# Interleaving the input RMSNorm/transpose stage of a hybrid attention and retention block with the first pass of its retention state

## The chip, the cores and the metric

The kernel runs on the eight cores of one Trainium2 chip. Each core takes half of one of four sequences: 4096 tokens of its own (x_main) and the 4096 tokens before them (x_prev, zeros on the cores with a first half). There is no communication between cores. The time is that of the slowest core, in microseconds (us), from device timestamps.

## The reference

A decoder block with two token mixers that read one normalised input, and an MLP:

```python
xn = rmsnorm(x, norm1_g)                      # x: (4, 8192, 1024) float32
qa, ka, va, qr, kr, vr, gr, gate_a, gate_b = split(xn @ w_in)   # w_in: 1024 x 12800
o_a = dilated_attention(rmsnorm(qa), rmsnorm(ka), va)           # 3 groups of 4 heads
o_r = retention(qr, kr, vr)                   # 4 heads, key 256, value 512
#   state = state * g**128 + (k * zeta)^T v   per chunk of 128 tokens
o_r = groupnorm(o_r) * silu(gr)
y = sigmoid(gate_a) * (o_a @ w_proj_a) + sigmoid(gate_b) * (o_r @ w_proj_b)
x = x + y @ w_out
x = x + relu(rmsnorm(x, norm2_g) @ w_up)**2 @ w_down
```

For a core with a second half, retention needs the state that the 4096 tokens before leave behind. It is accumulated in a stage of its own, R0, from the keys and values of x_prev (w_in columns 5632 to 8703, in the code C_KR on).

## The kernel before

**Program order.** The kernel writes its operations into one list per engine through a small helper class (`Prog`): `P.op` appends to the list of pe, act, dve or pool, `P.dma` to that of the SP queue or, with queue="pool", of POOL. Each engine works its list strictly in order. Before an operation the helper puts waits on semaphores, found from the `Buf` objects it reads and writes: a reader waits for the last writers, a writer for the last writers and all readers. This holds for two DMAs that write the same Buf too: the second waits until the first has landed. `P.barrier` makes every engine wait for all others and for all DMAs.

**Preparation.** SP loads small constants, five of them into one Buf (B_const). POOL casts all weights from float32 to bfloat16 in HBM, 20 DMAs in all: w_in in 8 pieces of 128 whole rows, then w_proj_a, w_proj_b (2), w_out, w_up (4), w_down (4). They begin at once and run beside what follows.

**Stage X.** 16 groups of 4 tiles of 128 tokens, first 8 groups of x_prev and then 8 of x_main. A tile is loaded into one of three slots (xin), and `norm_T` makes ACT square and sum it, take Ln and Exp for the factor, DVE scale it into xnb (one of two; SCALAR_TENSOR_TENSOR, "STT" below), PE transpose it in eight 128x128 pieces into one PSUM bank, and ACT or DVE in turn copy it to stg (one of two, 512 tokens). After four tiles SP stores stg to xnT_d in HBM (1 MB). Since SP works in order, the loads of the next group are issued behind this store. A barrier follows.

**Stage R0.** S32 (8 banks' worth of float32 state, 128 x 512 each) is set to zero by eight memsets on POOL, wkv (1024 x 3072 bfloat16, in SBUF) is loaded from the cast w_in_b by six DMAs on SP, and 8 tiles of 512 tokens follow. For each, xt (one of two slots) is loaded from xnT_d; 24 groups of eight matmuls (four token blocks by six column groups) make K and V, in PSUM banks 0 to 5 in turn; DVE scales K into Kz (2 TENSOR_SCALAR per group), ACT and DVE in turn copy V into Vr; then for each of eight pieces hc of the state four matmuls go to bank 6 or 7, and DVE adds it to the decayed S32 ("STT" too). A tile has 224 matmuls of 128x512. At the end ACT casts S32 to Sbf, and a barrier follows.

**Later stages** (attention A, retention and projections B1, MLP) are the same in both kernels. They read xnT_d and the cast weights.

The lines of the profile are those of helpers: L19 is a matmul, L23 a transpose, L27 an activation, L31 a copy or cast on ACT, L35 one on DVE, L39 tensor_tensor, L44 tensor_scalar, L49 STT, L53 a memset, L61 any DMA.

Of the kernel before, what the change touches and what calls it, by code (L numbers as in the profile page):

```python
# [6 lines left out]
F32 = mybir.dt.float32  # L7
BF16 = mybir.dt.bfloat16
# [43 lines left out]
def MS(ap, val):  # L52
    return lambda e: e.memset(ap, val)  # L53
# [6 lines left out]
def DMA(out, in_, **kw):  # L60
    return lambda e: e.dma_start(out=out, in_=in_, **kw)  # L61
# [194 lines left out]
def build_nc(debug=False):  # L256
# [13 lines left out]
    w_in = din("w_in", [D, IN_W])  # L270
# [31 lines left out]
    P = Prog(nc)  # L302
# [27 lines left out]
    def finish():  # L330
        P.barrier()
        P.flush()
        return nc
# [24 lines left out]
    GBASE = (G.off + 63) // 64 * 64  # L358
# [13 lines left out]
    P.op("dve", MS(mhalf, -0.5), writes=[B_const])  # L372
    P.op("dve", TS(gq, gq, float(128.0 ** -0.5), None, ALU.mult), reads=[B_const], writes=[B_const])

    WB = {}
    for name, src, dst, rows, nch in (
        ("w_in", w_in, w_in_b, D, 8), ("wa", w_proj_a, wa_b, 512, 1), ("wb", w_proj_b, wb_b, 2048, 2),
        ("wout", w_out, wout_b, D, 1), ("wup", w_up, wup_b, D, 4), ("wdown", w_down, wdown_b, 4096, 4),
    ):
        b = Buf(name)  # L380
        ds = P.dsem("w_" + name)
        step = rows // nch
        for i in range(nch):
            P.dma(DMA(dst[i * step:(i + 1) * step, :], src[i * step:(i + 1) * step, :]), ds, writes=[b], queue="pool")
        WB[name] = b

    evac_rr = [0]
# [15 lines left out]
                 reads=[B_xnb_, B_const], writes=[PB[bank]])  # L403
        evac_copy(dst, pbh[bank][:, 0:1024].rearrange("p (k t) -> p k t", k=8), [PB[bank]], [B_dst])

    C = Carver(GBASE)
    g1bc = C([1, D], F32)
    B_g1 = Buf("g1bc")
    P.dma(DMA(g1bc, norm1_g.partition_broadcast(128)), newds(), writes=[B_g1])
# [7 lines left out]
    xnb = [C([D], BF16) for _ in range(2)]  # L417
    B_xnb = [Buf() for _ in range(2)]
    stg = [C([8, 512], BF16) for _ in range(2)]
    B_stg = [Buf() for _ in range(2)]  # L420
    ds_stg = [P.dsem("stg%d" % i) for i in range(2)]
    XN = [Buf("xnT_d%d" % i) for i in range(16)]
    xnT_v = xnT_d.rearrange("(k p) t -> p k t", p=128)
    for grp in range(16):
        sg = grp % 2
        for sub in range(4):
            tt = grp * 4 + sub
            src = x_prev if tt < 32 else x_main
            r0 = (tt % 32) * 128
            sl = tt % 3  # L430
            P.dma(DMA(xin[sl], src[r0:r0 + 128, :]), ds_xin[sl], writes=[B_xin[sl]])
            norm_T(xin[sl], B_xin[sl], g1bc[:, 0, :], B_g1, junk, B_junk, ssx[tt % 2], B_ssx[tt % 2],
                   xnb[tt % 2], B_xnb[tt % 2], tt % 2, stg[sg][:, :, sub * 128:(sub + 1) * 128], B_stg[sg])
        P.dma(DMA(xnT_v[:, :, grp * 512:(grp + 1) * 512], stg[sg]), ds_stg[sg], reads=[B_stg[sg]], writes=[XN[grp]])
    P.barrier()
    if debug == "X":
        return finish()

    C = Carver(GBASE)
    S32 = C([8, 512], F32)  # L440
    Sbf = C([8, 512], BF16)
    B_S32 = [Buf("S32_%d" % i) for i in range(8)]
    B_Sbf = [Buf("Sbf_%d" % i) for i in range(8)]
    SBASE = (C.off + 63) // 64 * 64
    for hc in range(8):
        P.op("pool", MS(S32[:, hc, :], 0.0), writes=[B_S32[hc]])
    C = Carver(SBASE)
    wkv = C([8, 3072], BF16)
    B_wkv = Buf("wkv")
    ds_wkv = P.dsem("wkv")  # L450
    w_in_v = w_in_b.rearrange("(k p) c -> p k c", p=128)
    for i in range(6):
        P.dma(DMA(wkv[:, :, i * 512:(i + 1) * 512], w_in_v[:, :, C_KR + i * 512:C_KR + (i + 1) * 512]),
              ds_wkv, reads=[WB["w_in"]], writes=[B_wkv])
    xt = [C([8, 512], BF16) for _ in range(2)]
    B_xt = [Buf() for _ in range(2)]
    ds_xt = [P.dsem("r0x%d" % i) for i in range(2)]
    Kz = [C([4, 1024], BF16) for _ in range(2)]
    B_Kz = [Buf() for _ in range(2)]
    Vr = [C([4, 2048], BF16) for _ in range(2)]  # L460
    B_Vr = [Buf() for _ in range(2)]
    mmrr = 0
    for i in range(8):
        s2 = i % 2
        P.dma(DMA(xt[s2], xnT_v[:, :, i * 512:(i + 1) * 512]), ds_xt[s2], reads=[XN[i]], writes=[B_xt[s2]])
        for sub in range(4):
            for cg in range(6):
                bk = mmrr % 6
                mmrr += 1
                for kc in range(8):  # L470
                    P.op("pe", MM(pb[bk], xt[s2][:, kc, sub * 128:(sub + 1) * 128], wkv[:, kc, cg * 512:(cg + 1) * 512],
                                  kc == 0, kc == 7), reads=[B_xt[s2], B_wkv], writes=[PB[bk]])
                if cg < 2:
                    for hh in range(2):
                        h = cg * 2 + hh
                        P.op("dve", TS(Kz[s2][:, sub, h * 256:(h + 1) * 256], pb[bk][:, hh * 256:(hh + 1) * 256],
                                       zeta512[:, sub, h:h + 1], None, ALU.mult),
                             reads=[PB[bk], B_const], writes=[B_Kz[s2]])
                else:
                    evac_copy(Vr[s2][:, sub, (cg - 2) * 512:(cg - 1) * 512], pb[bk], [PB[bk]], [B_Vr[s2]])  # L480
        for hc in range(8):
            h = hc // 2
            bk = 6 + hc % 2
            for sub in range(4):
                P.op("pe", MM(pb[bk], Kz[s2][:, sub, hc * 128:(hc + 1) * 128], Vr[s2][:, sub, h * 512:(h + 1) * 512],
                              sub == 0, sub == 3), reads=[B_Kz[s2], B_Vr[s2]], writes=[PB[bk]])
            P.op("dve", STT(S32[:, hc, :], S32[:, hc, :], _HC["g512"][h], pb[bk], ALU.mult, ALU.add),
                 reads=[PB[bk], B_S32[hc]], writes=[B_S32[hc]])
    for hc in range(8):
        P.op("act", ACP(Sbf[:, hc, :], S32[:, hc, :]), reads=[B_S32[hc]], writes=[B_Sbf[hc]])  # L490
    P.barrier()
# [37 lines left out]
    def a_load_w(j):  # L529
        wsrcs = [w_in_v[:, :, c0:c0 + 1536].rearrange("p k (g j c) -> p k g j c", g=3, j=4)[:, :, :, j, :]  # L530
                 for c0 in (C_QA, C_KA, C_VA)]
        for i3, wsrc in enumerate(wsrcs):
            for kc in range(8):
                P.dma(DMA(W_A[:, i3, kc], wsrc[:, kc]), ds_WA, reads=[WB["w_in"]], writes=[B_WA])
        P.dma(DMA(abias[j % 2], c_abias.rearrange("p (g j) c -> p g j c", g=3)[:, :, j, :]), ds_ab[j % 2], writes=[B_ab[j % 2]])

    def a_load_x(pi):
# [7 lines left out]
    for pi, (j, s) in enumerate(pairs):  # L545
        halo = (s == 1)
        h = s % 2
        X = xs[pi % 2]
# [127 lines left out]
        for step in range(len(units) + SK):  # L676
            if step < len(units):
                front(step)
            if step - SK >= 0:
# [4 lines left out]
              reads=B_sq, writes=[OA[j][s - 2]])  # L684
# [4 lines left out]
    C = Carver(SBASE)  # L689
# [12 lines left out]
    B_wb = [Buf() for _ in range(NW)]  # L702
    ds_wb = [P.dsem("wb%d" % i) for i in range(NW)]
# [62 lines left out]
    for i in range(8 if 'T1' not in KN else 1):  # L766
# [5 lines left out]
              reads=[OA[jj][i // 4] for jj in range(4)], writes=[B_oat[s2]])  # L772
# [52 lines left out]
        for sub in range(4):  # L825
# [4 lines left out]
            for h in range(4):  # L830
                ob = 1 + h
                P.op("pe", MM(pb[ob], pTr[pr][:, h, :], VrB[:, sub, h * 512:(h + 1) * 512], True, False),
                     reads=[B_pTr[pr], B_VrB], writes=[PB[ob]])
                for c in range(2):
                    hc = h * 2 + c
                    P.op("pe", MM(pb[ob], qkT[:, hc, tsl], Sbf[:, hc, :], False, c == 1),
                         reads=[B_qT, B_Sbf[hc]], writes=[PB[ob]])
            for h in range(4):
                ob = 1 + h
                P.op("dve", lambda e, o_=stats[pr][:, h, :], i_=pb[ob]: e.bn_stats(out=o_, in_=i_),  # L840
                     reads=[PB[ob]], writes=[B_st[pr][h]])
                P.op("dve", lambda e, o_=mv[pr][:, h, :], i_=stats[pr][:, h, :]: e.bn_aggr(out=o_, in_=i_),
                     reads=[B_st[pr][h]], writes=[B_st[pr][h]])
            P.op("act", ACTF(rstd[pr], mv[pr][:, :, 1], AF.Ln, bias=epsc, scale=1.0),
                 reads=B_st[pr] + [B_const], writes=[B_rs[pr]])
            P.op("act", ACTF(rstd[pr], rstd[pr], AF.Exp, scale=-0.5), reads=[B_rs[pr]], writes=[B_rs[pr]])
            P.op("dve", STT(nmr[pr], mv[pr][:, :, 0], -1.0, rstd[pr], ALU.mult, ALU.mult),
                 reads=B_st[pr] + [B_rs[pr]], writes=[B_nm[pr]])
            for h in range(4):
                ob = 1 + h  # L850
                P.op("act", ACTF(oh[h], pb[ob], AF.Identity, bias=nmr[pr][:, h:h + 1], scale=rstd[pr][:, h:h + 1]),
                     reads=[PB[ob], B_rs[pr], B_nm[pr]], writes=[B_oh[h]])
            for hc in range(8):
# [3 lines left out]
                     reads=[B_KzB, B_VrB], writes=[PB[sbk]])  # L857
# [157 lines left out]
```

How the kernel before makes its waits and increments, by code:

```python
            def body(eng):  # L189
                for waits, fn, signaling, ds in self.ops[ename]:
                    for w in waits:
                        if w[0] == "eng":
                            eng.wait_ge(esem[w[1]], sig[w[1]][w[2]])
                        else:
                            eng.wait_ge(w[1].sem, w[2])
                    if fn is None:
                        continue
                    ins = fn(eng)
                    if ds is not None:
                        ins.then_inc(ds.sem, 16)
                    elif signaling:
                        ins.then_inc(esem[ename], 1)
```

## Time and profile before

| | us |
|---|---|
| median of 3 runs | 6271.29 (6260.05 to 6332.37) |
| the profiled execution | 6262.58 |
| its span, slowest core (core 0) | 6260.7 |
| spans of all cores | 6206.7 to 6260.7 |

| engine | busy us | share |
|---|---|---|
| PE matmul | 4036.4 | 64% |
| ACT | 1706.4 | 27% |
| DVE | 1595.9 | 25% |
| POOL | 554.3 | 9% |

The shares are averages over stages with different limits. X ends at about 818 us, R0 at 1263, A at 2600, B1 at 4820. "Idle before" in a row is the time in which the engine stood still before this instruction, and behind the arrow is what ended it. SPq rows are DMA issues of the SP queue; their time is that of issuing, not of the transfer. The granted clock is TensorE's, as a share of full speed.

### The profile page before, as it was taken

The numbers are of one execution on the slowest core, as the hardware profiler recorded it, in microseconds if no ns is written. First come the engines' busy times: TensorE is split into PE (matmuls) and PEld (weight loads), VectorE is DVE, ScalarE is ACT, GpSimd is POOL, SyncE is SP. The second block draws the span as 40 slices with busy tenths as digits, with TensorE's granted clock in tenths as the row PEclk, the third lists the DMA queues.
The fourth block names the chain that finished last, engine by engine and source line by source line (L and its number), as shares of the span: only waits on it lengthen the run. The fifth ranks groups of instructions, "written<-read, shape, count | busy, mean of one in ns | idle before, by whom it ended". The sixth has DMA issues, their size and how long they took to land.

```text
span 6260.7 us, 84392 instructions; the slowest of 8 cores (6206.7 to 6260.7 us)
## 1 busy us (share of the span) xinstructions
PE 4036.4 (64%) x23928; PEld 2198.2 (35%) x24248; DVE 1595.9 (25%) x2554; ACT 1706.4 (27%) x3478; POOL 554.3 (9%) x736
## 2 busy tenths in 40 slices
PE   0001159947676767587777777777766577767677
PEld 0000124434444445233333333333332344544445
DVE  0002223315555555522322223121322000000000
ACT  0012310025454544350413324041422111121111
POOL 0000000000000000010101011010101112222122
PEclk9999999979898988888888888889888788888888
DMA  9994320020303030224242332424143200000000
GB/s 108 135 137 121 121 88 21 14 99 5 103 5 103 5 103 5 90 75 139 74 138 78 108 125 68 139 74 150 55 132 107 85 28 28 14 28 28 27 28 21
DMA packets 359320, 470.92 MB, mean 75 GB/s; under 512 B 52208, under 2 KB 310000, under 8 KB 356976
## 3 DMA queue, kind: packets, MB, share of 16 engines
q1 hardware_dynamic: 356784, 415.17, 20.8%
q0 software_dynamic: 2080, 50.33, 6.7%
q8 instruction: 205, 3.36, 0.2%
q14 instruction: 251, 2.06, 0.1%
HBM read 461.28 MB, written 104.86 MB: 90 GB/s over the span
## 4 chain that ended last, share of the span: by engine, by line
PE 56%; DMA 17%; DVE 9%; ACT 7%; issue 6%; another core or an unknown queue 2%; SPq 1%; POOL 1%; POOLq 0%; DVEq 0%; ACTq 0%
PE pb L19 54%; ACT arena L27 6%; DMA arena<-w_in_b 6%; DVE arena L49 4%; DMA arena<-x_prev 3%; PE pb L23 2%; DVE arena L39 2%; DMA arena<-out 2%; ACT arena L31 1%; DMA arena<-xnT_d 1%; DVE arena L57 1%; DMA out<-arena 1%; SPq L61 1%; DVE arena L840 1%
## 5 line engine op out<-in xcount | busy, mean ns | idle before, releaser
L19 PE MATMUL pb<-arena 128*128 128x512 bf16 (+2 forms) x22392 | 3856.4, 329 | 1009.3 <-DVE arena L49 244.9
L19 PEld LDWEIGHTS pb<-arena 128*128 128x128 bf16 x22712 | 2056.7, 106 | 2796.4 <-issue 1386.6
L39 DVE TENSOR_TENSOR arena<-pb,arena 128x256 f32<-128x256 f32 (+2 forms) x992 | 518.3, 566 | 2125.3 <-PE pb L19 2123.4
L23 PE MATMUL pb<-arena 128*128 128x128 bf16 x1536 | 193.0, 297 | 1208.0 <-DVE arena L49 1084.0
L39 POOL TENSOR_TENSOR arena<-arena 128x256 bf16<-128x256 bf16 (+1 forms) x704 | 540.1, 770 | 4863.9 <-ACT arena L27 2448.3
L27 ACT ACTIVATE arena<-arena 128x256 bf16<-128x256 f32 (+4 forms) x952 | 459.4, 485 | 1323.1 <-DMA arena<-out 692.1
L27 ACT ACTIVATE arena<-pb 128x256 bf16<-128x256 f32 (+1 forms) x984 | 476.2, 486 | 1101.3 <-PE pb L19 891.0
L23 PEld LDWEIGHTS pb<-arena 128*128 128x128 bf16 x1536 | 144.1, 133 | 1258.7 <-issue 1258.5
L31 ACT CAST arena<-pb 128x512 bf16<-128x512 f32 (+1 forms) x252 | 146.1, 580 | 1516.7 <-PE pb L19 1516.4
L27 ACT ACTIVATE arena<-pb,arena 128x128 f32<-128x128 bf16 (+2 forms) x856 | 422.5, 568 | 146.6 <-PE pb L19 73.8
L49 DVE SCALAR_TENSOR_TENSOR arena<-arena 128x1024 bf16<-128x1024 f32 (+1 forms) x128 | 132.3, 1034 | 873.7 <-ACT arena L27 873.7
L49 DVE SCALAR_TENSOR_TENSOR arena<-pb,arena 128x512 bf16<-128x512 f32 x216 | 214.5, 993 | 382.6 <-ACT arena L27 361.6
L35 DVE CAST arena<-pb 128x512 bf16<-128x512 f32 x188 | 130.0, 691 | 601.2 <-PE pb L19 584.2
L49 DVE SCALAR_TENSOR_TENSOR arena<-arena,pb 128x512 f32<-128x512 f32 x320 | 209.5, 684 | 48.9 <-PE pb L19 46.6
L44 DVE TENSOR_SCALAR arena<-pb,arena 128x256 bf16<-128x256 f32 (+1 forms) x256 | 92.1, 411 | 249.8 <-PE pb L23 144.3
L31 ACT CAST arena<-arena 128x512 bf16<-128x512 f32 x264 | 141.1, 631 | 6.6 <-DVE arena L49 6.6
L840 DVE BATCH_NORM_STATS2 arena<-pb 128x6 f32<-128x512 f32 x128 | 89.4, 699 | 136.3 <-PE pb L19 135.4
L27 ACT ACT_TABLE_LOAD x26 | 33.4, 1283 | 271.5 <-DMA arena<-x_prev 191.5
L35 DVE COPY arena<-pb 128x256 f32<-128x256 f32 (+1 forms) x176 | 86.9, 494 | 68.8 <-PE pb L23 60.7
L57 DVE RECIPROCAL arena<-arena 128x2048 f32<-128x2048 f32 x8 | 103.6, 12953 | 0.8
L31 ACT COPY arena<-pb 128x1024 bf16<-128x1024 bf16 x48 | 48.6, 1012 | 152.9 <-PE pb L23 152.9
L35 DVE CAST arena<-arena 128x128 bf16<-128x128 f32 x2 | 0.4, 224 | 156.9 <-DMA arena<-c_zeta 156.9
(16 smaller groups left out, 74.6 us busy)
## 6 DMA issues: line engine op xcount, KB each, us to landing
arena<-w_in_b SPq DMA_DIRECT2D x134, 1024.0 KB, 5.4
arena<-xnT_d SPq DMA_DIRECT2D x12, 4096.0 KB, 15.1
arena<-wb_b SPq DMA_DIRECT2D x32, 1024.0 KB, 5.6
w_in_b<-w_in POOLq DMA_DIRECT2D x8, 3200.0 KB, 30.9
arena<-x_prev SPq DMA_DIRECT2D x32, 512.0 KB, 20.9
xnT_d<-arena SPq DMA_DIRECT2D x16, 1024.0 KB, 5.5
arena<-x_main SPq DMA_DIRECT2D x32, 512.0 KB, 6.6
arena<-xnT_d SPq DMA_DIRECT2D x16, 1024.0 KB, 11.0
```

Source lines behind the costliest of these rows:

```text
L19: return lambda e: e.matmul(out, lhsT=lhsT, rhs=rhs, start=start, stop=stop)
L23: return lambda e: e.transpose(out=out, in_=in_, identity=identity)
L27: return lambda e: e.activation(out=out, in_=in_, func=func, **kw)
L31: return lambda e: e.copy(out=out, in_=in_)
L35: return lambda e: e.tensor_copy(out=out, in_=in_)
L39: return lambda e: e.tensor_tensor(out=out, in0=in0, in1=in1, op=op)
L44: return lambda e: e.tensor_scalar(out=out, in0=in0, scalar1=s1, scalar2=None, op0=op0)
L49: return lambda e: e.scalar_tensor_tensor(out=out, in0=in0, scalar=scalar, in1=in1, op0=op0, op1=op1)
L57: return lambda e: e.reciprocal(out=out, in_=in_)
L61: return lambda e: e.dma_start(out=out, in_=in_, **kw)
L840: P.op("dve", lambda e, o_=stats[pr][:, h, :], i_=pb[ob]: e.bn_stats(out=o_, in_=i_), reads=[PB[ob]], writes=[B_st[pr][h]])
```

## The change

The barrier between X and R0 is taken out, and both become functions, of one group and of one tile, that are called in turn. S32, Sbf and wkv get places of their own beside the buffers of X. wkv is no longer loaded from the cast w_in_b but cast by POOL directly from w_in into SBUF, ahead of all other casts. The cast of w_in is split by columns: those of attention in 4 pieces, the rest in 8, each with its own Buf. The transposes of X use banks 4 and 5, so that projections have banks 0 to 3 instead of 0 to 5.

```diff
+    wkv = C([8, 3072], BF16)
+    for i in range(6):
+        P.dma(DMA(wkv[:, :, i * 512:(i + 1) * 512], w_in_f[:, :, C_KR + i * 512:C_KR + (i + 1) * 512]),
+              ds_wkv, writes=[B_wkv], queue="pool")
     WB = {}
-    for name, src, dst, rows, nch in (
-        ("w_in", w_in, w_in_b, D, 8), ("wa", w_proj_a, wa_b, 512, 1), ("wb", w_proj_b, wb_b, 2048, 2),
-        ("wout", w_out, wout_b, D, 1), ("wup", w_up, wup_b, D, 4), ("wdown", w_down, wdown_b, 4096, 4),
+    for name, src, dst, rows, nch, c0, c1 in (
+        ("w_in_att", w_in, w_in_b, D, 4, 0, C_QR), ("w_in_rest", w_in, w_in_b, D, 8, C_QR, IN_W),
+        ("wa", w_proj_a, wa_b, 512, 1, 0, D), ("wb", w_proj_b, wb_b, 2048, 2, 0, D),
+        ("wout", w_out, wout_b, D, 1, 0, D), ("wup", w_up, wup_b, D, 4, 0, 4096), ("wdown", w_down, wdown_b, 4096, 4, 0, D),
     ):
...
-            P.dma(DMA(dst[i * step:(i + 1) * step, :], src[i * step:(i + 1) * step, :]), ds, writes=[b], queue="pool")
+            P.dma(DMA(dst[i * step:(i + 1) * step, c0:c1], src[i * step:(i + 1) * step, c0:c1]), ds, writes=[b], queue="pool")
...
-    for grp in range(16):
+    for hc in range(8):
+        P.op("pool", MS(S32[:, hc, :], 0.0), writes=[B_S32[hc]])
+
+    def x_group(grp):
         sg = grp % 2
         for sub in range(4):
...
             norm_T(xin[sl], B_xin[sl], g1bc[:, 0, :], B_g1, junk, B_junk, ssx[tt % 2], B_ssx[tt % 2],
-                   xnb[tt % 2], B_xnb[tt % 2], tt % 2, stg[sg][:, :, sub * 128:(sub + 1) * 128], B_stg[sg])
+                   xnb[tt % 2], B_xnb[tt % 2], 4 + tt % 2, stg[sg][:, :, sub * 128:(sub + 1) * 128], B_stg[sg])
...
-    P.barrier()
...
-    for i in range(6):
-        P.dma(DMA(wkv[:, :, i * 512:(i + 1) * 512], w_in_v[:, :, C_KR + i * 512:C_KR + (i + 1) * 512]),
-              ds_wkv, reads=[WB["w_in"]], writes=[B_wkv])
...
-    for i in range(8):
+    def r0_tile(i):
+        nonlocal mmrr
         s2 = i % 2
         P.dma(DMA(xt[s2], xnT_v[:, :, i * 512:(i + 1) * 512]), ds_xt[s2], reads=[XN[i]], writes=[B_xt[s2]])
         for sub in range(4):
             for cg in range(6):
-                bk = mmrr % 6
+                bk = mmrr % 4
...
+    x_group(0)
+    x_group(1)
+    for i in range(8):
+        r0_tile(i)
+        if 2 * i + 2 < 16:
+            x_group(2 * i + 2)
+        if 2 * i + 3 < 16:
+            x_group(2 * i + 3)
```

The places that load weights later read the Buf of their part of w_in.

## Rows read from the trace of the kernel before

**Rows 1.** The table of stretches, core 0; columns as in its second line.
```profile
core 0: us, PE busy (x) PEld busy (x) DVE busy (x) ACT busy (x) POOL busy (x), PEclk, DMA share, GB/s
0.00:155.00 155.00, 0.00 (x0) 0.00 (x0) 0.00 (x0) 0.00 (x0) 3.48 (x10) 1.00 0.90 107
155.00:520.00 365.00, 19.33 (x154) 14.85 (x155) 32.23 (x35) 43.72 (x91) 6.99 (x14) 1.00 0.95 135
520.00:818.00 298.00, 45.40 (x360) 34.67 (x358) 71.41 (x67) 91.78 (x198) 0.00 (x0) 1.00 0.36 120
818.00:857.00 39.00, 0.04 (x1) 0.17 (x3) 0.00 (x0) 0.00 (x0) 3.78 (x8) 1.00 0.65 205
857.00:1263.00 406.00, 391.57 (x1756) 171.68 (x1790) 143.75 (x256) 41.51 (x71) 0.00 (x0) 1.00 0.06 17
1263.00:1338.00 75.00, 0.27 (x1) 0.13 (x2) 0.41 (x1) 0.87 (x2) 0.00 (x0) 0.52 0.35 102
```

**Rows 2.** Timeline of POOL, core 0: start, us, engine, line, operation, idle before.
```profile
94.34 0.52 POOL L61 DMA_DIRECT2D w_in_b<-w_in  x1 [29.01 <-DMA w_in_b<-w_in]
...
482.71 0.50 POOL L61 DMA_DIRECT2D wdown_b<-w_down  x1 [22.17 <-DMA wdown_b<-w_down]
818.10 3.78 POOL L53 MEMSET arena<- 128x512 f32 x8 [334.89 <-DMA xnT_d<-arena]
```

**Rows 3.** Timeline of POOL on core 7, with that core's span.
```profile
core 7 of [0, 1, 2, 3, 4, 5, 6, 7], span 6258.7 us
...
503.53 0.50 POOL L61 DMA_DIRECT2D wdown_b<-w_down  x1 [25.29 <-DMA wdown_b<-w_down]
```

**Rows 4.** Timeline of all engines, core 0, one group of stage X.
```profile
575.37 0.38 SPq L61 DMA_DIRECT2D xnT_d<-arena  x1
575.84 10.38 SPq L61 DMA_DIRECT2D arena<-x_prev  x4
582.60 1.06 ACT L27 ACTIVATE arena<-arena 128x1024 bf16<-128x1024 f32 x1 [10.66 <-DMA arena<-x_prev]
...
584.53 1.28 DVE L49 SCALAR_TENSOR_TENSOR arena<-arena 128x1024 bf16<-128x1024 f32 x1 [9.25 <-ACT arena L27]
...
586.07 1.01 PE L23 MATMUL pb<-arena 128*128 128x128 bf16 x8 [11.58 <-DVE arena L49]
...
602.08 0.38 SPq L61 DMA_DIRECT2D xnT_d<-arena  x1
```

**Rows 5.** The same timeline, state matmuls of one tile of R0 and of the next.
```profile
901.11 1.89 PE L19 MATMUL pb<-arena 128*128 128x512 bf16 x8 [1.01 <-DVE arena L35]
...
909.28 0.69 DVE L49 SCALAR_TENSOR_TENSOR arena<-arena,pb 128x512 f32<-128x512 f32 x1 [0.18 <-PE pb L19]
...
951.56 13.82 PE L19 MATMUL pb<-arena 128*128 128x512 bf16 x58 [1.01 <-DVE arena L35]
```

**Rows 6.** The chain of work that ended last, start of R0: start, us, what.
```profile
848.02 8.29 DMA arena<-xnT_d
...
856.96 12.49 PE pb L19 x49
...
869.50 10.74 PE pb L19 x49
```

**Rows 7.** Timeline of the SP queue, core 0: stores of groups 0 and 1.
```profile
227.34 0.38 SPq L61 DMA_DIRECT2D xnT_d<-arena  x1
...
353.37 0.38 SPq L61 DMA_DIRECT2D xnT_d<-arena  x1
```

**Rows 8.** DMA issues: KB each, median us to landing; R0's xt, then a constant.
```profile
arena<-xnT_d SPq DMA_DIRECT2D x6, 1024.0 KB, 5.4
...
arena<-c_ident SPq DMA_DIRECT2D x1, 64.0 KB, 1.8
```

**Rows 9.** DMA queues, stretch 0 to 460 us: packets, MB, share of 16 engines.
```profile
q1 hardware_dynamic: 13209, 11.67, 11.3%
```

**Rows 10.** Timeline of PE, the last matmuls of R0.
```profile
1254.77 7.77 PE L19 MATMUL pb<-arena 128*128 128x512 bf16 x31
```

More of the change, by code:

```diff
@@ L373, in build_nc @@
     P.op("dve", TS(gq, gq, float(128.0 ** -0.5), None, ALU.mult), reads=[B_const], writes=[B_const])
+    C = Carver(GBASE)
+    S32 = C([8, 512], F32)
+    Sbf = C([8, 512], BF16)
+    B_S32 = [Buf("S32_%d" % i) for i in range(8)]
+    B_Sbf = [Buf("Sbf_%d" % i) for i in range(8)]
+    SBASE = (C.off + 63) // 64 * 64
+    C = Carver(SBASE)
+    wkv = C([8, 3072], BF16)
+    B_wkv = Buf("wkv")
+    ds_wkv = P.dsem("wkv")
+    w_in_f = w_in.rearrange("(k p) c -> p k c", p=128)
+    for i in range(6):
+        P.dma(DMA(wkv[:, :, i * 512:(i + 1) * 512], w_in_f[:, :, C_KR + i * 512:C_KR + (i + 1) * 512]),
+              ds_wkv, writes=[B_wkv], queue="pool")
     WB = {}
-    for name, src, dst, rows, nch in (
-        ("w_in", w_in, w_in_b, D, 8), ("wa", w_proj_a, wa_b, 512, 1), ("wb", w_proj_b, wb_b, 2048, 2),
-        ("wout", w_out, wout_b, D, 1), ("wup", w_up, wup_b, D, 4), ("wdown", w_down, wdown_b, 4096, 4),
+    for name, src, dst, rows, nch, c0, c1 in (
+        ("w_in_att", w_in, w_in_b, D, 4, 0, C_QR), ("w_in_rest", w_in, w_in_b, D, 8, C_QR, IN_W),
+        ("wa", w_proj_a, wa_b, 512, 1, 0, D), ("wb", w_proj_b, wb_b, 2048, 2, 0, D),
+        ("wout", w_out, wout_b, D, 1, 0, D), ("wup", w_up, wup_b, D, 4, 0, 4096), ("wdown", w_down, wdown_b, 4096, 4, 0, D),
     ):
@@ L404, in norm_T @@
         evac_copy(dst, pbh[bank][:, 0:1024].rearrange("p (k t) -> p k t", k=8), [PB[bank]], [B_dst])
-    C = Carver(GBASE)
+    xt = [C([8, 512], BF16) for _ in range(2)]
+    B_xt = [Buf() for _ in range(2)]
+    ds_xt = [P.dsem("r0x%d" % i) for i in range(2)]
+    Kz = [C([4, 1024], BF16) for _ in range(2)]
+    B_Kz = [Buf() for _ in range(2)]
+    Vr = [C([4, 2048], BF16) for _ in range(2)]
+    B_Vr = [Buf() for _ in range(2)]
     g1bc = C([1, D], F32)
@@ L423, in build_nc @@
     xnT_v = xnT_d.rearrange("(k p) t -> p k t", p=128)
-    for grp in range(16):
+    w_in_v = w_in_b.rearrange("(k p) c -> p k c", p=128)
+    for hc in range(8):
+        P.op("pool", MS(S32[:, hc, :], 0.0), writes=[B_S32[hc]])
+    def x_group(grp):
         sg = grp % 2
@@ L432, in build_nc @@
             norm_T(xin[sl], B_xin[sl], g1bc[:, 0, :], B_g1, junk, B_junk, ssx[tt % 2], B_ssx[tt % 2],
-                   xnb[tt % 2], B_xnb[tt % 2], tt % 2, stg[sg][:, :, sub * 128:(sub + 1) * 128], B_stg[sg])
+                   xnb[tt % 2], B_xnb[tt % 2], 4 + tt % 2, stg[sg][:, :, sub * 128:(sub + 1) * 128], B_stg[sg])
         P.dma(DMA(xnT_v[:, :, grp * 512:(grp + 1) * 512], stg[sg]), ds_stg[sg], reads=[B_stg[sg]], writes=[XN[grp]])
-    P.barrier()
[L436 to L451, printed above, removed]
-    for i in range(6):
-        P.dma(DMA(wkv[:, :, i * 512:(i + 1) * 512], w_in_v[:, :, C_KR + i * 512:C_KR + (i + 1) * 512]),
-              ds_wkv, reads=[WB["w_in"]], writes=[B_wkv])
[L455 to L461, printed above, removed]
     mmrr = 0
-    for i in range(8):
+    def r0_tile(i):
+        nonlocal mmrr
         s2 = i % 2
@@ L533, in a_load_w @@
             for kc in range(8):
-                P.dma(DMA(W_A[:, i3, kc], wsrc[:, kc]), ds_WA, reads=[WB["w_in"]], writes=[B_WA])
+                P.dma(DMA(W_A[:, i3, kc], wsrc[:, kc]), ds_WA, reads=[WB["w_in_att"]], writes=[B_WA])
         P.dma(DMA(abias[j % 2], c_abias.rearrange("p (g j) c -> p g j c", g=3)[:, :, j, :]), ds_ab[j % 2], writes=[B_ab[j % 2]])
@@ L754, in wload @@
         view = wbuf[sl].rearrange("p (k c) -> p k c", k=KC)
-        P.dma(DMA(view, src_v[:, :, c0:c0 + ncols]), ds_wb[sl], reads=[WB[wbuf_name]], writes=[B_wb[sl]])
+        P.dma(DMA(view, src_v[:, :, c0:c0 + ncols]), ds_wb[sl], reads=[WB[wbuf_name if wbuf_name != "w_in" else "w_in_rest"]], writes=[B_wb[sl]])
         return view, B_wb[sl]
```

## The prediction

> **What bounds the kernel now.** I read the table of stretches first [rows 1]. The change touches only what lies before 1263 us. Stage X (norm and transpose of 64 token tiles into xnT_d) runs to 818 us. The reader is to see that no compute engine is full there: TensorE is busy 19 us out of 365, then 45 out of 298. Up to about 505 us the DMA engines are full (0.90 and 0.95) with POOL's casts of the weights; from 520 on they are at 0.36. Then 39 us load wkv, and stage R0 has TensorE busy 392 of 406 us. So X is a long thin stage and R0 a dense one, which invites laying one over the other. The question is what order each engine then works in.
>
> The timeline of POOL [rows 2] shows its casts one after another: a cast of w_in is issued every 29.5 us, "idle before" ended by the landing of the previous one, since two casts that write one Buf wait for each other. The last cast is issued at 482.7 us on core 0 and at 503.5 us on core 7 [rows 3]. The eight memsets of S32 stand behind them on POOL; before, they are not wanted until R0 and cost nothing.
>
> The timeline of one group of four tiles in the free part of X [rows 4] shows what X is made of. The store of a group is issued at 575.37, and the next store at 602.08: 26.7 us. 7.23 us of it are the wait from store issue to the first Square, because SP issues a group's first loads only behind the previous store; the rest, 19.5 us, is a chain Square, STT, eight transposes, copy, in which ACT, DVE and PE wait for each other. In all 16 groups nothing of this is bound by one engine.
>
> R0 runs with a period of 50.45 us for each of eight tiles (state matmuls begin at 901.11 and at 951.56 [rows 5]). Its first matmuls are slow: 49 take 12.49 us where the next 49 take 10.74 [rows 6].
>
> **The change, part by part.** *Order.* Every engine here runs its list in order. The new list is x0, x1, tile 0, x2, x3, tile 1, ... x14, x15, tile 7. Within it nothing of tile i+1 can pass the transposes of the two groups before it on PE, and no STT of a group can pass tile i's evacuations on DVE. The interleaving is by whole blocks of 50 and 45 us, so X and R0 lie behind each other as before; only edges overlap.
>
> *The S32 memset.* This is the new wait. The first tile's state matmuls fill banks 6 and 7, whose DVE evacuation needs S32, whose memset stands behind all casts on POOL. Behind the waiting evacuation on DVE are all STTs of x2 and on; PE waits for a bank, so every transpose behind it waits too. When is it late? x0 and x1 were finished at 353 us before (their stores are issued at 227.3 and 353.4 [rows 7]) and come no later now, with shorter casts beside them; tile 0 adds at most 50 us for an xt load in the full DMA phase and 50 of matmuls. So PE stands by about 450 us at the latest, while POOL issues its last cast far later. The memset decides, whatever the first two groups cost.
>
> *The time of the last cast.* Before: 482.7 us on core 0. Added: six casts of 1024 KB to wkv, one after another. At the w_in rate (3200 KB in 29.5 us [rows 2]) one is 9.4 us; I take 11 with a completion and its small 1 KB pieces, 66 us for six. No row shows a cast into SBUF: the lower bound is SP's plain load of the same size and shape, 5.4 us [rows 8], 33 us in all; the upper bound is that each takes as long as the nearest POOL cast, 29.5 us, 177 in all. w_in is now cast in 12 pieces rather than 8, four more completions at about 2 us (the small loads of rows 8 land in 1.8 us at least): +8. Against it, the SP queue moves less in that time: 11 tiles, two stores and one xt instead of 24 tiles and five stores, 8 MB less; the SP queue's 11.67 MB take 11.3% of 460 us [rows 9], so 8 MB are up to 36 us, and I take 20. Sum: 482.7 + 66 + 8 - 20 = 536.7; the first memset ends 1 us later. On core 7 by the same sum 557.5.
>
> The Trainium skill (DMA: Bandwidth & Descriptors, section Anatomy of one DMA, the gpsimd path) fits a cast's queue with 2.0 us plus bytes over 436 GB/s. By its figure, with the 2 MB read, an estimate is 6.8 us for each wkv cast, and the sum below would be 25 us lower. The w_in casts of rows 2 take 29.5 us where the same fit gives 17, so the trace disagrees.
>
> *After the memset.* The rest of tile 0's state matmuls with their evacuations take 7 us (as 901.1 to 908 in rows 5). Then seven times (two groups, one tile). From the end of the last state matmul:
> - its evacuation ends at 0.85 us (0.18 + 0.69 [rows 5]), then the first STT starts. Its tile was loaded and squared meanwhile. In rows 4 the STT starts 1.93 us after the Square, so the chain is as if the Square had begun at -1.1.
> - 19.5 us of chain, 7.2 us of wait between the two groups (the second group's loads still stand behind the first's store), 19.5 us of chain: the second store is issued at 45.1.
> - then SP issues xt, behind that store of 1 MB. A load of 1 MB alone lands in 5.4 us [rows 8]; after a tile load of 512 KB issued right behind a store, the Square starts 6.8 us later [rows 4]; the two first xt loads together took from 848.02 to 856.96 [rows 6], 8.9 us. I take 8.9 (bounds 5.5 and 10): the first matmul at 54.0. In the kernel before, this load was made a tile ahead.
> - tile: 50.45 us, plus the slow start, 12.49 - 10.74 = 1.75 us [rows 6], paid once before and now seven more times: 52.2. The granted clock falls to 0.5 when PE is all but idle: 0.52 over 1263:1338 with 0.27 us of PE work [rows 1]. The eight transposes of a tile take 1.01 us in rows 4, already the slow rate, so they lose nothing.
>
> One pass is 54.0 + 52.2 = 106.2 us, seven are 743. Bounds for a pass: 101 (5.5 us load, no slow start) and 112 (10 us load, transposes and loads of the groups delayed by the 1 MB transfers). Tile and two groups cost 50.4 + 53.4 = 103.8 before, so a pass is no cheaper than what it replaces: the gain at the seam (6 us of first load and chain) is less than the exposed xt load and slow start (11 us).
>
> *Small things at nothing.* The wkv load from w_in_b (39 us before [rows 1]) is gone; it is in POOL's part now. Banks: 4 instead of 6 for projections; one group of eight matmuls is 1.75 us and an evacuation of a bank is of the order of the 0.69 us of the STT [rows 5], hidden with two banks already. The count of evacuations per block is even, so ACT and DVE keep their shares. The casts of the later weights and the split into w_in_att and w_in_rest are done by 600 us, before any reader after 1260. Stages A and after are the same lists behind the same barrier.
>
> *Sum.* Core 0: 537.7 + 7 + 743 = 1287.7, against 1262.5 before (the end of the last state matmul, 31 matmuls of 7.77 us from 1254.77 [rows 10]): +25. Core 7: casts 20.8 us later, +46, on its span of 6258.7 us [rows 3]: 6304.7. The profiled execution lasted 6262.6 us with a span of 6260.7, so +1.9: 6307. The median of the runs shown is 6271, 9 us above that execution; part of the difference between cores may even out. I say **6305 us**.
>
> **Rivals.**
> 1. *Real overlap, faster.* The memset does not gate, because tile 0 comes late anyway or POOL gets to it early. Then tile 0 would end near 350 us and the passes start at once, those inside the cast phase longer by what groups cost there (x1 took 126 us [rows 7] instead of 26.7). About 350 + 743 + 60 = 1153, 110 us less: 6155. For it: it is what separate stages allow; against it, POOL's list and the waits in rows 2. To fall under -2% (125 us) the passes would also have to be shorter. Chance 0.05.
> 2. *The casts into SBUF are slow, slower.* Each of the six is cut into 1024 pieces of 1 KB (128 partitions by 8), where a cast of w_in before moved whole rows. At the upper bound (177 us for six) the last cast is 111 us later, 6416. It decides for slower by 2% from 6397, that is from about 26 us a cast, or from 20 with passes at 112. Chance 0.10.
> 3. *The start does better.* Casts into SBUF at the lower bound (-33), passes at 101 (-36): 6236, within 2%. It is the low edge. Chance 0.15.
> 4. *The change does nothing at all:* gains at the seams and the memset cancel to within 15 us of 6263. That is part of my own range; chance 0.15.
>
> **How the numbers follow.** My forecast, memset gates and passes of 104 to 110 us, has 0.55. The range must leave out no more than 2 in 10: from 6230 (rival 3) to 6400 (slow casts short of rival 2). About 2% (6146 to 6397) is what a measurement tells from no change. Faster by over 2% is rival 1 with luck, 0.04; slower by over 2% is rival 2, 0.10; within 2% the rest, 0.86.
>
> **What would show it.** Right: TensorE idle in one long wait (over 150 us) that ends within 1 us of POOL's memsets; these right behind the last wdown cast, at 510 to 600 us; after it a saw-tooth of about 54 us of thin and 52 of dense TensorE work, seven times; the first matmuls after each thin part slow; stage A starting 10 to 60 us later than 1264. Wrong: memsets before 400 us; transposes between the matmuls of a tile; wkv casts of under 6 or over 20 us; passes under 98 us; or a difference that arises after stage A has begun.

## The result

The changed kernel is slower. Its ratio to the kernel before is 1.016 (95% interval 1.009 to 1.0229), and in a second measurement 1.0129 (1.0105 to 1.0153): some 80 to 100 us more, at 6347 to 6356 us against 6260 to 6284. Both intervals exclude 1, so it is a loss, of 1.6% by the one and 1.3% by the other. (All times here leave out executions in which one die ran at a lower granted clock, of either kernel; the medians with them are 6673 us after and 6308 before.) The first ratio still holds two times that lie 1% above the others, 6432 us after and 6332 before, which is why it is the larger and the wider one.

The forecast was 6305 us, 42 us above the profiled execution of before. The sign and the standstill behind the memset were right; the size was about half of what was measured, because a term of the pass was missing.

The rows below are from a profiled execution of the changed kernel at 6356 us (core 6, its slowest core, span 6354.6 us). First the table of stretches, with the columns of [rows 1]:

```profile
0.00:155.00 155.00, 19.57 (x107) 11.01 (x108) 16.09 (x23) 18.95 (x39) 7.37 (x13) 1.00 0.91 140
155.00:240.00 85.00, 34.32 (x159) 15.22 (x156) 10.10 (x19) 5.41 (x11) 2.08 (x4) 0.72 0.85 106
240.00:540.00 300.00, 0.00 (x0) 0.00 (x0) 0.00 (x0) 0.00 (x0) 8.03 (x16) 0.50 0.88 110
540.00:1345.00 805.00, 416.51 (x2023) 195.92 (x2024) 217.07 (x311) 148.65 (x306) 4.29 (x9) 0.73 0.21 66
```

The third line is the point: for 300 us neither TensorE nor DVE nor ACT does anything, while POOL issues casts and the DMA engines are 0.88 busy. After it TensorE is busy for half of 805 us, in a saw-tooth. Stage A begins at 1352.2 us, against 1264.5 on the slowest core before: 88 of the 94 us of span are lost before stage A (84 in the mean of all eight cores). The last 6 us are the sum of what the later stages differ by between these two cores: A 1340.0 us against 1333.7, B1 2216.8 against 2223.0, MLP 1445.6 against 1439.6. The cores of one kernel differ by as much (B1 2213 to 2223 us before), so no cause is sought for them. In both kernels stage A takes some 1335 us on four of the cores and 1300 on the other four, so that the slowest core is one of the first four.

What ended the 300 us, from the waits of the stretch 200 to 560 us (who waited for whom: us, times, longest) and from POOL's timeline, where [rows 2] and [rows 3] have the same instructions before:

```profile
DVE arena L49 <- POOL arena L53: 360.0, 1, 360.0
PE pb L19 <- DVE arena L49: 358.8, 1, 358.8
```
```profile
14.33 0.89 POOL L61 DMA_DIRECT2D arena<-w_in  x1 [11.67 <-DMA arena<-w_in]
...
63.59 0.87 POOL L61 DMA_DIRECT2D arena<-w_in  x1 [7.78 <-DMA arena<-w_in]
...
547.13 0.50 POOL L61 DMA_DIRECT2D wdown_b<-w_down  x1 [18.78 <-DMA wdown_b<-w_down]
547.62 3.81 POOL L53 MEMSET arena<- 128x512 f32 x8
```

DVE's first addition to S32 waits 360 us for a memset of 0.5 us, and TensorE waits for DVE. The memsets follow the last cast at once.

Where the other loss sits, SP's timeline: the end of the first pass's groups, then one whole pass (two groups and a tile), beside [rows 4]:

```profile
602.12 0.38 SPq L61 DMA_DIRECT2D xnT_d<-arena  x1
602.99 0.38 SPq L61 DMA_DIRECT2D arena<-xnT_d  x1
...
682.28 0.38 SPq L61 DMA_DIRECT2D xnT_d<-arena  x1
...
709.05 0.38 SPq L61 DMA_DIRECT2D xnT_d<-arena  x1
719.49 0.38 SPq L61 DMA_DIRECT2D arena<-xnT_d  x1
...
795.81 0.38 SPq L61 DMA_DIRECT2D xnT_d<-arena  x1
```

and TensorE's at the end of the same wait:

```profile
725.64 9.53 PE L19 MATMUL pb<-arena 128*128 128x512 bf16 x37 [17.47 <-DMA arena<-xnT_d]
```

The two groups are 26.8 us apart, as forecast. But between the second store and the load of xt, which stand next to each other in SP's list, there are 10.4 us in which SP issues nothing. In the first pass there are not: the load of xt goes out 0.9 us behind the store (602.99 against 602.12). In the six later passes the gap is 10.4 to 10.8 us, the same on all eight cores to within 0.03 us.

### The profile page after: what moved, and what is told of

It is laid out like the page before. It is cut to its first block, busy times and chain, and to the rows that moved or that the text cites. A ratio compares the mean times of both kernels' runs of the same rounds, so it can differ in the third digit from the quotient of the medians.

```text
span 6554.6 us, 84401 instructions; the slowest of 8 cores (6335.7 to 6554.6 us)
## 1 busy us (share of the span) xinstructions
PE 4290.0 (65%) x23924; PEld 2278.6 (35%) x24248; DVE 1597.8 (24%) x2554; ACT 1705.6 (26%) x3478; POOL 562.2 (9%) x746
## 4 chain that ended last, share of the span: by engine, by line
PE 57%; DMA 17%; DVE 8%; ACT 7%; issue 7%; another core or an unknown queue 2%; SPq 1%; POOL 1%; POOLq 0%; DVEq 0%; ACTq 0%
PE pb L19 55%; ACT arena L27 5%; DMA arena<-w_in_b 5%; DVE arena L49 4%; DMA w_in_b<-w_in 3%; PE pb L23 2%; DMA arena<-out 2%; DVE arena L39 2%; DMA arena<-xnT_d 2%; ACT arena L31 1%; DMA wdown_b<-w_down 1%; DVE arena L57 1%; DMA arena<-w_in 1%; DMA out<-arena 1%
## 5 line engine op out<-in xcount | busy, mean ns | idle before, releaser
L19 PE MATMUL pb<-arena 128*128 128x512 bf16 (+2 forms) x22388 | 4111.7, 345 | 1430.9 <-DVE arena L49 569.5
L19 PEld LDWEIGHTS pb<-arena 128*128 128x128 bf16 x22712 | 2138.6, 110 | 3388.1 <-issue 2358.3
L23 PEld LDWEIGHTS pb<-arena 128*128 128x128 bf16 x1536 | 142.6, 132 | 878.7 <-issue 878.6
```

The lines of the kernel that those rows point to most:

```text
L19: return lambda e: e.matmul(out, lhsT=lhsT, rhs=rhs, start=start, stop=stop)
L23: return lambda e: e.transpose(out=out, in_=in_, identity=identity)
```

## The experiments

The theory after reading this trace: (1) the memset behind the casts holds everything until 547 us; (2) block-wise order makes a pass no cheaper than the separate stages; (3) the part of the pass that the forecast lacked is 10.4 us of SP working through redundant waits. The helper adds a wait for each earlier reader of a Buf that is about to be overwritten. A slot of xt has had 192 matmuls as readers, so 193 or 194 waits stand before its next load, each already met. 10.4 us over 192 is 54 ns for each. The slot of the first pass has had no readers yet, which fits its short gap.

**The memset alone.** In the changed kernel:

```diff
+    for hc in range(8):
+        P.op("pool", MS(S32[:, hc, :], 0.0), writes=[B_S32[hc]])
     for i in range(6):
         P.dma(DMA(wkv[:, :, i * 512:(i + 1) * 512], ...), ds_wkv, writes=[B_wkv], queue="pool")
...
-    for hc in range(8):
-        P.op("pool", MS(S32[:, hc, :], 0.0), writes=[B_S32[hc]])
```

> The changed kernel with one thing moved: the eight memsets of S32 stand ahead of all casts in POOL's list. Theory 1 (the memset behind the casts is what held everything): TensorE's wait from about 235 to 542 us is gone; groups 2 to about 5 and tiles 1 and 2 run inside the cast phase, slowly, and from then on five passes of 114 us follow. R0 ends near 1185 us instead of 1335; the time falls by 120 to 170 us against the changed kernel, to about 6200. Rival (the DMA queues are full until 540 us anyway, so that nothing is gained by starting sooner): the time falls by less than 40 us.

Measured: 6185 to 6188 us, ratio to before 0.9864 (0.9835 to 0.9892), so 165 us under the changed kernel. Stage A begins at 1184.5 us on its slowest core. The rival (starting sooner gains nothing) is excluded. TensorE's timeline on core 7 shows what took the place of the one long wait:

```profile
184.47 1.89 PE L19 MATMUL pb<-arena 128*128 128x512 bf16 x8 [1.01 <-DVE arena L35]
186.51 5.96 PE L19 MATMUL pb<-arena 128*128 128x512 bf16 x24 [0.15 <-DVE arena L49]
...
309.83 44.12 PE L19 MATMUL pb<-arena 128*128 128x512 bf16 x192 [42.99 <-DMA arena<-xnT_d]
...
469.39 1.01 PE L23 MATMUL pb<-arena 128*128 128x128 bf16 x8 [66.68 <-DVE arena L49]
...
557.34 43.25 PE L19 MATMUL pb<-arena 128*128 128x512 bf16 x192 [61.32 <-DMA arena<-xnT_d]
```

The state matmuls now run through at 186 us. Loads of xt and of X tiles then wait beside the casts (43, 67 and 61 us), so that two passes get done in the time the casts take, and the last cast is issued at 597 us instead of 547. Of the 360 us of standstill 165 come back.

**The redundant waits of one load.** In the changed kernel, one line in r0_tile, ahead of the load:

```diff
+        B_xt[s2].reads = B_xt[s2].reads[-1:]
         P.dma(DMA(xt[s2], xnT_v[:, :, i * 512:(i + 1) * 512]), ds_xt[s2], reads=[XN[i]], writes=[B_xt[s2]])
```

> The changed kernel, but the load of xt keeps only the last of the 192 waits on PE's matmuls that its slot's readers leave in SP's list (193 or 194 waits stand before each of six loads; they all follow from the last). Theory A (the 10.4 us between a group's store and the next xt load are SP working off 192 waits that are long met, 54 ns each): the load follows the store within 1 us, a pass falls from 113.8 to about 103.5 us, and the time falls by 6 x 10.4 = 62 us. Rival B (the 10.4 us are a real wait, for a store or for a slot): nothing changes.

Measured: 6309 us (slowest span 6307.4), 41 to 47 us under the changed kernel, where 62 were expected. SP's and TensorE's timelines on core 7:

```profile
680.75 0.38 SPq L61 DMA_DIRECT2D xnT_d<-arena  x1
707.28 0.38 SPq L61 DMA_DIRECT2D xnT_d<-arena  x1
707.85 0.43 SPq L61 DMA_DIRECT2D arena<-xnT_d  x1
...
788.17 0.38 SPq L61 DMA_DIRECT2D xnT_d<-arena  x1
```
```profile
717.76 42.55 PE L19 MATMUL pb<-arena 128*128 128x512 bf16 x189 [11.37 <-DMA arena<-xnT_d]
```

The load is now issued 0.6 us behind the store, with nothing but the waits taken away. That settles theory 3 against its rival. The waits taken out, 191, were worth 9.9 us, which is 52 ns for each. The pass is 107.4 us here, not 103.5, because the load now runs right behind the 1 MB store and takes 9.9 us to the first matmul (707.85 to 717.76) instead of 6.2 (719.49 to 725.64). Ten microseconds of SP's time were given back in part by a longer landing.

**The load a tile ahead.** In the changed kernel the load of xt for tile i + 1 is issued at the start of tile i; all waits stay.

```diff
-        P.dma(DMA(xt[s2], ...i...), ds_xt[s2], reads=[XN[i]], writes=[B_xt[s2]])
+        for ii in ([0, 1] if i == 0 else [i + 1]):
+            if ii < 8:
+                P.dma(DMA(xt[ii % 2], ...ii...), ds_xt[ii % 2], reads=[XN[ii]], writes=[B_xt[ii % 2]])
```

> The changed kernel with the load of xt for the next tile issued at the start of the tile before it, as the kernel before had it in effect; all 192 waits stay. If the exposed part of a pass is the waits and the landing of xt together (10.4 + 6.4 us), a pass falls from 113.8 to about 97 us, and the time by some 6 x 17 + 6 = 105 us. If only the landing counts, by 40 us; if the waits now hold up the loads of the X tiles behind them on SP, by less than 62.

Measured: 6226 to 6243 us, ratio to before 0.9937 (0.9913 to 0.9961), some 110 to 125 us under the changed kernel. TensorE on core 0:

```profile
595.16 1.01 PE L23 MATMUL pb<-arena 128*128 128x128 bf16 x8 [4.42 <-DVE arena L49]
596.39 42.13 PE L19 MATMUL pb<-arena 128*128 128x512 bf16 x188 [0.22 <-issue]
...
689.77 1.01 PE L23 MATMUL pb<-arena 128*128 128x128 bf16 x8 [4.42 <-DVE arena L49]
691.01 42.60 PE L19 MATMUL pb<-arena 128*128 128x512 bf16 x188 [0.22 <-issue]
```

The tile starts 0.2 us behind the last transposes, and this pass is 94.6 us (95.6 in the mean of the next five), where 97 were expected. Both the waits and the landing were exposed; the 192 waits are still there, under the tile before. With this alone the changed kernel beats the kernel before, standstill and all, by 0.6%. (Some of that is the cast of wkv into SBUF, see the next run.)

**The other part of the change alone.** The kernel before, its stages and barrier untouched, with wkv cast by POOL into SBUF ahead of the other casts.

```diff
+    for i in range(6):
+        P.dma(DMA(wkv[:, :, i * 512:(i + 1) * 512], w_in_f[...]), ds_wkv, writes=[B_wkv], queue="pool")
...
-    for i in range(6):
-        P.dma(DMA(wkv[:, :, i * 512:(i + 1) * 512], w_in_v[...]), ds_wkv, reads=[WB["w_in"]], writes=[B_wkv])
```

> The kernel before with one part of the change alone: wkv is cast by POOL straight into SBUF ahead of the other casts (six more DMAs; w_in stays in 8 pieces of whole rows), and the stages X and R0 stay apart with their barrier. Theory: the 36 us of loading wkv between the stages go, but the casts end some 60 us later; X starts sooner, since the constants land in some 40 us instead of 155, and ends within 30 us of 818. Net gain 10 to 70 us, R0 ending at 1190 to 1250. Rival: X is held by the casts for as long as they are longer, and there is no gain.

No time of the whole chip can be given for this run. On cores 0 to 3 of the profiled execution the spans are 6194 to 6238 us, against 6207 to 6261 for the same cores before, 13 to 26 us less. POOL's and SP's timelines on core 0:

```profile
587.45 0.50 POOL L61 DMA_DIRECT2D wdown_b<-w_down  x1 [24.40 <-DMA wdown_b<-w_down]
```
```profile
820.18 0.38 SPq L61 DMA_DIRECT2D xnT_d<-arena  x1
825.93 304.00 SPq L61 DMA_DIRECT2D arena<-xnT_d  x8
1241.56 7.19 SPq L61 DMA_DIRECT2D arena<-w_in_b  x4
```

The last cast is issued 105 us later than in [rows 2], where some 60 were expected, but the last store of X is 7 us later only (820.2 against 813.2), and the load of wkv between the stages is gone: stage A begins 23 us sooner (21 to 26 on the four cores). So this part of the change is a small gain, and the loss lies in the rest. The split of the cast of w_in and the four banks instead of six had no run of their own; but a tile in the changed kernel takes 52.3 us, what was forecast without a price for the banks, so the order of the lists is what is left.

**Redundant waits left out everywhere, in the kernel before.** No operation changes; of the readers of a Buf on one engine only the last is waited for.

```diff
+            last = {}
             for r in b.reads:
+                last[(r[0], id(r[1]) if r[0] == "dma" else r[1])] = r
+            for r in last.values():
                 self._need(eng, r, waits, "war")
```

> The kernel before, with redundant waits left out everywhere (SP's list has 803 waits instead of 11625, ACT's 4612 instead of 5780, POOL's 871 instead of 3913); no operation changes. At 54 ns a wait the 1153 in front of a load of xs in stage A are 62 us of SP's time, in part hidden. If they are exposed where TensorE waits for xs (30 us between two pairs of stage A in the kernel before), the span falls by 20 to 200 us, all in stage A; stages X and R0 stay within 5 us, since there the 193 waits lie a tile ahead. Rival: the waits cost nothing anywhere but in the changed kernel.

Measured: 6158 us (a single time), with spans of 6042 to 6157 us against 6207 to 6261. R0 ends at 1248 to 1267 us on six cores, as before. On cores 0 and 1 it ends 50 us later; their granted clock was 0.81 to 0.84 from 838 to 1150 us where the other six show 1.00, and why only theirs stays open. On cores 4 to 7, without that, the spans are 6042 to 6095 us against 6207 to 6259, about 163 us less: in the range expected, but not where it was expected. Stage A is 4 to 10 us shorter on most cores, stage B1 about 38 us. Most of it is in the MLP (1328 to 1331 us on six cores, 1360 on cores 2 and 3, against 1440 to 1443), here the kernel before (core 0) and this one (core 4), columns as in [rows 1]:

```profile
4821.00:6260.00 1439.00, 986.93 (x6352) 653.65 (x6400) 96.42 (x112) 264.65 (x657) 311.71 (x512) 0.84 0.10 36
```
```profile
4714.00:6042.00 1328.00, 953.69 (x6400) 636.38 (x6400) 96.46 (x112) 265.27 (x657) 314.05 (x512) 0.85 0.11 39
```

111 us less with the same work. POOL's first write to hT in each of 16 blocks, the first apart, has 128 readers to wait for, the matmuls of the block before. The waits of 1000 us of the MLP, before (4900 to 5900 us, core 0) and without the redundant waits (4800 to 5800 us, core 4):

```profile
ACT arena L27 <- POOL arena L39: 93.5, 45, 7.2
```
```profile
ACT arena L27 <- POOL arena L39: 4.6, 6, 0.8
```

So the expectation that stage A's 1153 waits before each load of xs are what costs was wrong: nearly all of them are hidden. Those of POOL in the MLP are not. At the 52 ns of SP they would be 15 x 128 x 52 ns = 100 us, an estimate not far from the 111. No run takes out POOL's waits alone, and which waits cost the 38 us of B1 stays open.

**The three put right together, still in blocks.** Memsets first, xt a tile ahead, redundant waits left out everywhere.

> The changed kernel with its block order kept and all three defects taken out: memsets ahead of the casts, xt loaded a tile ahead, and redundant waits (all but the last reader of a Buf on each engine) left out everywhere. If these add up: memset first gave 162 us of span and the xt load 107 for seven passes, of which some five lie after the casts, 75 us; 6348 - 162 - 75 = 6110, and less what the waits cost in later stages. If removing waits everywhere does more than in R0, the later stages (A above all, where 1153 waits stand before a load of xs) get shorter by up to 8 x 40 us, which the run on the kernel before shows by itself.

Measured: 5888 to 5891 us, ratio to before 0.9409 (0.9358 to 0.9459). Stage A begins at 988 to 1058 us, the MLP takes about 1330. The 6110 of the simple sum was too high by about 220 us: on its slowest core (core 3) the MLP and B1 account for 140 (1441 to 1330 and 2213 to 2184), the rest lies before B1.

Against the run with the same waits left out and separate stages, stage A begins some 200 to 260 us sooner. In the part without casts a pass is 96 us against the 103.8 of separate stages, which gives 8 us a pass. Most of the gain lies beside the casts: there X waits for its loads, and three tiles of R0 run in that time. On core 3 TensorE is busy for 180 of the first 600 us, in the kernel before for 19 of the first 520 [rows 1].

**Interleaving at the grain of a tile.** One X tile's Square to STT, and the transposes of the tile before, behind every third group of projection matmuls; six slots for X tiles instead of three; the three repairs above.

```diff
                 else:
                     evac_copy(Vr[s2][...], pb[bk], [PB[bk]], [B_Vr[s2]])
+                if cg % 3 == 1:
+                    x_step()          # front of tile tt, transposes of tile tt - 1
+                if sub == 1 and cg == 5 and i + 1 < 8:
+                    xt_load(i + 1)
```

> The interleaving done at the grain of one X tile: one X tile's front (Square, Ln, Exp, STT) and the transposes of the tile before stand after every third group of eight projection matmuls, x tiles in six slots loaded six ahead, xt a tile ahead, memsets first, redundant waits left out. If TensorE and the X chain now overlap, a pass is about 50.5 + 8 us in the free part; the cast phase to about 590 us still holds the first three or four passes at some 110 us. R0 then ends at 750 to 900 us against 1185 with blocks, and the time is 5750 to 5950. Rival (X tiles put PE to waiting inside a tile): passes above 80 us, R0 ending after 1000.

Measured: 5625 and 5667 us, ratio to before 0.9019 (0.8926 to 0.9113), better than expected. Stage A begins at 764 to 773 us on cores 0 to 3. The last cast is issued at 660 to 681 us there, not at 590, so all passes but the last lie in the cast phase. TensorE is busy for 453 of the first 773 us; that most of the rest is the casts, the next run shows. Three stretches of core 0:

```profile
300.00:400.00 100.00, 72.65 (x367) 33.61 (x373) 38.58 (x57) 29.52 (x58) 3.05 (x6) 0.88 0.98 176
400.00:500.00 100.00, 44.03 (x223) 20.04 (x225) 22.64 (x34) 14.95 (x31) 1.48 (x3) 0.75 1.00 129
...
700.00:773.00 73.00, 66.34 (x304) 28.78 (x309) 30.18 (x50) 15.12 (x27) 0.00 (x0) 0.98 0.05 17
```

**The casts out of the way.** As the fine interleaving, but of the casts only wkv and the attention columns of w_in come first, the others after R0's barrier.

> As the fine interleaving, but only the casts of wkv and of w_in's attention columns stand first; all other casts (17.3 of 25 million weights, 18 DMAs) are issued after R0, beside stage A. If the cast phase is what holds the first passes, R0 ends at 580 to 680 us, and stage A, whose DMA share is 0.14, takes up to 60 us longer: 5550 to 5750. Rival (the casts only move their price to stage A): no better than the fine interleaving alone.

Measured: 5716 to 5718 us, 50 to 90 us over the fine interleaving alone. Both theories are in part right. Stage A begins at 546 to 569 us, 11 to 34 us ahead of what was expected. What a pass costs in the part without casts can now be read, from the loads of xt on core 0:

```profile
257.48 0.43 SPq L61 DMA_DIRECT2D arena<-xnT_d  x1
...
311.88 0.41 SPq L61 DMA_DIRECT2D arena<-xnT_d  x1
...
365.61 0.43 SPq L61 DMA_DIRECT2D arena<-xnT_d  x1
```

A pass is 54 us, against 103.8 in separate stages and 96 in blocks. The overlap is real, and the rival of the fine interleaving (over 80 us) fell. But stage A then takes 1592 to 1656 us, on core 0 1656 instead of the 1319 of the run before. SP's timeline on core 0 shows one reason, first the kernel before, then this one:

```profile
1264.45 55.11 SPq L61 DMA_DIRECT2D arena<-w_in_b  x24
```
```profile
557.73 322.70 SPq L61 DMA_DIRECT2D arena<-w_in_b  x24
```

Stage A's weights come in 24 small loads of 96 KB, one after another. In the kernel before they took 55 us; beside the casts they take 13.4 us each.

The next run tests whether this is the price.

> As the fine interleaving with late casts, but POOL waits with these casts until stage A's first weights (24 loads of 96 KB) and first xs are in. Theory: what the late casts cost stage A is that those 24 serial small loads took 322.7 us beside them instead of 55; out of their way, A starts at about 565 us as before and takes 1300 to 1380 us instead of 1652, the time is 5380 to 5480. Rival (the casts slow stage A wherever they lie, through the loads of xs and of the next weights): A takes over 1450 us.

```diff
     a_load_w(0)
     a_load_x(0)
+    P.wait_bufs("pool", [B_WA, B_xs[0]])
+    cast_weights((("w_in_rest", ...), ..., ("wdown", ...)))
```

Measured: 5551 to 5554 us, ratio to before 0.885 (0.8828 to 0.8871). This is the version to keep: 11.5% under the kernel before and 12.6% under the changed one. The time is 70 us over the expected 5480. Stage A takes 1439 to 1446 us on four cores and 1466 to 1479 on the other four, over what theory said, and on the latter four over the rival's 1450 too. SP on core 7 shows why:

```profile
566.55 61.55 SPq L61 DMA_DIRECT2D arena<-w_in_b  x24
...
922.41 160.50 SPq L61 DMA_DIRECT2D arena<-w_in_b  x24
```

The first load of weights is back at 62 us, which is what theory said, but the second still meets the casts and takes 160, which is the rival's mechanism. TensorE on core 7, inside a tile of R0, for what fine interleaving looks like:

```profile
305.77 0.61 PE L23 MATMUL pb<-arena 128*128 128x128 bf16 x8
306.22 5.34 PE L19 MATMUL pb<-arena 128*128 128x512 bf16 x24
311.40 0.61 PE L23 MATMUL pb<-arena 128*128 128x128 bf16 x8
```

Eight transposes cost TensorE 0.45 us between matmuls, at a granted clock of 1.00, and nobody waits.

**The changed kernel again**, for the rows of the first section.

> The changed kernel once more, unaltered, for an undisturbed profile: POOL's memsets at 530 to 550 us, stage A beginning at 1340 to 1350 us on the slow pair members, spans near 6345 and 6295.

Measured: 6354 to 6356 us, memsets at 528 to 548 us, stage A from 1335 to 1352.

## Why the prediction was half right

- *The order of the lists, and the memset as the new wait.* Right. One wait of 359 us, ended by the memsets, which follow the last cast at once.
- *The time of the last cast.* Forecast 536.7 us on core 0 and 557.5 on core 7; measured 540.8 and 539.2, and 547.1 on core 6. Of its terms, a wkv cast of 11 us was about right: on core 6 they were issued 12.8, 11.6, 11.6, 17.4 and 8.7 us apart. But that the sum came within 4 us on core 0 was in good part luck. With the same six casts and X running on beside them (the run with wkv alone), the last cast was issued at 587.5 us, 105 us later than before, and not 66. In the changed kernel X stands still, and the last cast comes 47 us sooner than in that run (540.8), where the sum took off 20. Two terms of some 40 us each were missing or too small, and they cancel. On the slowest core the sum was 10 us too high. Rival 2, slow casts into SBUF, fell: 11.6 us is little over the 9.4 us at the rate of [rows 2]. The estimate of 6.8 us for such a cast, from the gpsimd-path fit of the Trainium skill (DMA: Bandwidth & Descriptors, section Anatomy of one DMA), is too low here by 5 us; all eight cores cast at once here, and no run shows a cast alone.
- *The groups and the tile in a pass.* Right to about half a microsecond. From the last state matmul to the first store 17.9 us (18.4 forecast), 26.8 between the stores (26.7), tile with slow start 52.3 (52.2). The remark that the seam gains 6 us does not fit the prediction's own terms, which give 53.4 - 45.1 = 8.3; nothing was worked out from it.
- *The load of xt.* This is the step that failed. It said "then SP issues xt, behind that store of 1 MB" and priced the issue at nothing. Measured: 10.4 to 10.8 us to the issue in six of seven passes, then 6.2 to the first matmul instead of 8.9. The first pass, without the redundant waits, had its load in 8.9 us and took 107.1 us (106.2 forecast); the other six took 114.2 each. The seven together took 792 us instead of 743, and these 49 us are what the profiled execution lies over the 6307 worked out for it: the cast, 10 us early on the slowest core, makes up for small rests of some 2 us behind the memset and 7 us later. With the waits alone taken out, the pass was 107.4 and the time 6309 us, near the forecast of 6305 for a kernel without them; there, too, a cast some 15 us early and passes 1.2 us long each offset one another in part.
- *Where it could have been seen.* Not in a wait on any engine, and not in what TensorE waited for: before, the load stood a tile ahead and its waits lay under 50 us of matmuls. It is in the code, in the loop of `_deps` over all readers of a Buf that is to be written. A moved step brings its waits along, and their number is a cost of its own when the queue is late.
- *Rival 1, real overlap.* Needed the memset out of the way, and with it (the first experiment) gave 6186 us where rival 1 had said 6155. That some of R0 then runs inside the cast phase was right for another kernel than this one. The closeness of the numbers is in part luck: tile 0 ended at 192 us and not near 350, the next two passes took 417 us beside the casts, and the later ones 114 each and not 106.
- *The range.* 6230 to 6400 us holds the times of 6347 to 6356, but only because it was wide. The two ends were built from casts and landing times. Neither end held the term that was missing.
- *The clock.* The transposes of the groups took 1.01 us for eight, as priced, but for the first eight behind a tile, which took 0.61 to 0.66 us. The granted clock was 0.73 over the saw-tooth (0.50 in the standstill and in the groups, 668 to 711 us), against 1.00 over 857:1263 in [rows 1]. For the part of X in [rows 1] the column lists 1.00 too, although eight transposes take the same 1.01 us there as at 0.50 after, so it does not show the level for that part.

## What to carry to other kernels

Where every engine works a list in order, interleaving two stages by whole blocks overlaps little more than the seams (96 us a pass against 103.8 here, with the loads ahead), unless one of the stages waits for something that the other doesn't need, as X did for its loads beside the casts. It also puts each block's loads on the path that were a block ahead before (114 us a pass): count every queue's list in the new order, SP and POOL too, and look for a small instruction that now stands behind a long queue. Interleave at the grain of the work that one engine can hide (here one tile of X per three groups of matmuls, 54 us a pass), and issue loads a block ahead. If a helper writes the waits, count them per instruction; waits that are long met are not free.

## What the runs showed of the hardware

- A wait on a semaphore that is already met cost SP about 52 ns (191 of them taken out: 9.9 us less between two DMA issues).
- Casts by DMA into SBUF in 1 KB pieces took 11.6 us in the median (8.7 to 17.4) for 1.05 MB written, 90 GB/s, against 111 GB/s for the casts of whole rows in the kernel before (3.28 MB in 29.5 us), with all eight cores casting.
- Casts are slowed by the stage that runs beside them: a quarter of w_up took 22 to 25 us with X running on (the run with wkv alone) and 19 to 20 us with X standing still (the changed kernel).
- A serial chain of 24 loads of 96 KB took 322.7 us beside casts and 55 us without. Beside the casts that is 2.4 MB at 7 GB/s, while the core's DMA engines moved 114 GB/s in all (557 to 880 us, core 0).
- Eight 128x128 transposes between dense matmuls took 0.45 us of TensorE's time at a granted clock of 1.00; in the groups of X, with TensorE idle between them and at 0.50, 1.01 us.
